# Output stage reordered on TensorE, and the scan's left factors moved from ScalarE to GpSimd

## The diff under test

In the output stage, TensorE's order within a step becomes: z projection, transposes of x1, transposes of y, output projection, logits. The output projection runs the 8 matmuls of the Fourier rows for both banks first, and waits for the copy of y (`catT`) only after them. VectorE copies `xT` before `catT`. In the scan, the left factors are made by GpSimd, one instruction for each block of 4 units (product of `lh` with four 0/1 columns of `sel`, into one of two tiles with all 128 rows), in place of ScalarE's copy of 32 rows for each unit. GpSimd's 4 weight casts of the first pass are issued in the second pass, which then has 20 of them in place of 16. The diff without the changes of tile shapes and of the host's `sel`:

```diff
@@ -273,6 +273,7 @@
                     yout = [sb("yout%d" % i, [128, D]) for i in range(NYO)]
+                    lhz.append(sb("lhz1", [128, 4, 2, 128], BF16))
         gates = sb("gates", [128, 2, NT])
@@ -632,7 +633,7 @@
 
-        C_FOUR, C_PH0, C_PH1, N_PH1 = 24, 28, 32, 16
+        C_FOUR, C_PH0, C_PH1, N_PH1 = 24, 28, 28, 20
         C_OUT = C_PH1 + N_PH1
@@ -996,7 +997,7 @@
         s_seg, s_cb = sem3("s_seg"), sem3("s_cb")
-        s_lhz, s_lz = sem3("s_lhz"), sem3("s_lz")
+        s_lhz = sem3("s_lhz")
         s_off, s_dg, s_exp, s_yd, s_mt, s_osc, s_ysum, s_ya = (sem3("s_off"), sem3("s_dg"), sem3("s_exp"), sem3("s_yd"), sem3("s_mt"), sem3("s_osc"),
@@ -1103,6 +1104,12 @@
+            def left_of(j):
+                if j >= 2:
+                    pool.wait_ge(s_seg, 8 * (j - 2) + 8)
+                pool.tensor_tensor(out=lhz[j % 2][:, :, :, :], in0=lh[:, :, j * 128:(j + 1) * 128].unsqueeze(1).to_broadcast([128, 4, 2, 128]),
+                                   in1=sel[:, 12:16].unsqueeze(2).unsqueeze(3).to_broadcast([128, 4, 2, 128]), op=ALU.mult).then_inc(s_lhz, 1)
+
@@ -1118,8 +1125,6 @@
                 pool.memset(lnX[d][:, :, 24:32], 0.0).then_inc(s_zero, 1)
-            for g in range(4):
-                pool.memset(lhz[g][:, :, :], 0.0).then_inc(s_lz, 1)
             pool.wait_ge(s_lnd, 2)
@@ -1128,13 +1133,19 @@
                 xdd_of(0, n)
-                if n % 7 == 0:
-                    cast_weights(pool, C_PH0 + n // 7 - 1, C_PH0 + n // 7)
             for n in range(3):
                 xdd_of(1, n)
+            pool.wait_ge(d_sel, 16)
+            pool.wait_ge(s_lh, 16)
+            left_of(0)
+            for i in range(NHS):
+                pool.wait_ge(d_hbw[i], hs_stores[i])
+            left_of(1)
             for j in range(32):
...
                     xdd_of(1, j + 3)
+                if 2 <= j + 1 < 32:
+                    left_of(j + 1)
                 if j >= 1:
@@ -1198,7 +1209,7 @@
                 ii = j % 4
-                pe.wait_ge(s_lhz, u + 1)
+                pe.wait_ge(s_lhz, j + 1)
                 pe.wait_ge(s_rh, 8 * (j // 4 + 1))
@@ -1206,7 +1217,7 @@
                         pe.wait_ge(s_exp, v - 2)
-                    pe.matmul(SEG[v % 3][:, :], lhsT=lhz[g][:, d, :], rhs=rh[(j // 4) % 2][d][:, :, ii * 128:(ii + 1) * 128],
+                    pe.matmul(SEG[v % 3][:, :], lhsT=lhz[j % 2][:, g, d, :], rhs=rh[(j // 4) % 2][d][:, :, ii * 128:(ii + 1) * 128],
                               start=True, stop=False)
@@ -1288,13 +1299,6 @@
                 act.copy(out=yout[j % NYO][:, g * 256:(g + 1) * 256], in_=YB[:, 128:384]).then_inc(s_yd, 1)
-
-            def left_of(u):
-                j, g = u // 4, u % 4
-                gp = slice(32 * g, 32 * g + 32)
-                if u >= 4:
-                    act.wait_ge(s_seg, 2 * (u - 4) + 2)
-                act.copy(out=lhz[g][gp, :, :], in_=lh[gp, :, j * 128:(j + 1) * 128]).then_inc(s_lhz, 1)
 
@@ -1329,10 +1333,6 @@
                 act.wait_ge(d_hbw[i], hs_stores[i])
-            act.wait_ge(s_lz, 4)
-            act.wait_ge(s_lh, 16)
-            for u in range(3):
-                left_of(u)
             for u in range(128):
@@ -1341,8 +1341,6 @@
                     act.activation(out=eb[u % 2][:, d, :], in_=SEG[v % 3][:, :], func=AF.Exp).then_inc(s_exp, 1)
-                if u + 3 < 128:
-                    left_of(u + 3)
                 if u >= 1:
@@ -1554,13 +1552,16 @@
                 pe.wait_ge(d_fq[q % 2], 16 * (q // 2 + 1))
-                pe.wait_ge(e_cat, i + 1)
                 for nb in range(2):
...
                         pe.wait_ge(e_x1, 2 * (i - 1) + nb + 1)
-                    for k in list(range(8, 12)) + list(range(8)):
-                        lh = catT[i % 2][:, k, :] if k < 8 else fq[q % 2][:, k - 8, (i % 4) * 128:(i % 4 + 1) * 128]
-                        mm = pe.matmul(bo[nb][:, :], lhsT=lh, rhs=wout[:, k, nb * 512:(nb + 1) * 512], start=(k == 8), stop=(k == 7))
+                    for k in range(4):
+                        pe.matmul(bo[nb][:, :], lhsT=fq[q % 2][:, k, (i % 4) * 128:(i % 4 + 1) * 128], rhs=wout[:, 8 + k, nb * 512:(nb + 1) * 512],
+                                  start=(k == 0), stop=False)
+                pe.wait_ge(e_cat, i + 1)
+                for nb in range(2):
+                    for k in range(8):
+                        mm = pe.matmul(bo[nb][:, :], lhsT=catT[i % 2][:, k, :], rhs=wout[:, k, nb * 512:(nb + 1) * 512], start=False, stop=(k == 7))
                     mm.then_inc(e_o, 1)
@@ -1586,13 +1587,12 @@
             for s in range(STEPS):
-                if 0 <= s - 1 < NT:
-                    turn_y(s - 1)
                 if s < NT:
...
                 if 0 <= s - 1 < NT:
+                    turn_y(s - 1)
                     project_o(s - 1)
@@ -1647,18 +1647,18 @@
             for s in range(STEPS):
+                if 0 <= s - 2 < NT:
+                    i = s - 2
+                    dve.wait_ge(e_xT, 2 * i + 2)
+                    if i >= 2:
+                        dve.wait_ge(e_lg, i - 1)
+                    copy_xT(i % 2, i)
                 if 0 <= s - 1 < NT:
...
                     dve.tensor_copy(out=catT[i % 2][:, :, :], in_=byT[:, :].bitcast(BF16).rearrange("p (k t) -> p k t", k=KC)).then_inc(e_cat, 1)
-                if 0 <= s - 2 < NT:
-                    i = s - 2
-                    dve.wait_ge(e_xT, 2 * i + 2)
-                    if i >= 2:
-                        dve.wait_ge(e_lg, i - 1)
-                    copy_xT(i % 2, i)
                 if s < NT:
@@ -2235,12 +2235,14 @@
     half, jj, rr = mrow // 12, (mrow % 12) // 4, mrow % 4
-    sel = np.zeros((128, 12), np.float32)
+    sel = np.zeros((128, 16), np.float32)
     for r in range(4):
...
     sel[:, 10], sel[:, 11] = -1.0 * (jj >= 1), -1.0 * (jj == 2)
+    for g in range(4):
+        sel[:, 12 + g] = np.arange(128) // 32 == g
     m["sel"] = sel
```

More of the change, by code:

```diff
@@ L104, in build @@
     w_eu_d = din("w_eu", [32, 128, KC, 512])
-    sel_d = din("sel", [128, 12])
+    sel_d = din("sel", [128, 16])
     w_ed_d = din("w_ed", [32, 128, 4, D])
@@ L249, in build @@
                 bq = [sb("bq%d" % i, [128, 4, 4, 128], BF16) for i in range(2)]
-                sel = sb("sel", [128, 12])
+                sel = sb("sel", [128, 16])
                 dneg = [sb("dneg%d" % i, [128, 128], BF16) for i in range(2)]
@@ L255, in build @@
                 neg = sb("neg", [128, 2, 4, 128], BF16)
-                lhz = [sb("lhz%d" % g, [128, 2, 128], BF16) for g in range(4)]
+                lhz = [sb("lhz0", [128, 4, 2, 128], BF16)]
                 xdd = [sb("xdd%d" % i, [128, D], BF16) for i in range(3)]
```

## What the kernel has to compute

```python
def ssd_scan(xd, da, bm, cm, h0):
...
    a_cs = jnp.cumsum(da, axis=2)
...
    seg = jnp.where(lower, a_lr[..., :, None] - a_lr[..., None, :], -jnp.inf)
    cb = jnp.einsum('bclgn,bcsgn->bcgls', cm, bm)
    y_diag = jnp.einsum('bcgrls,bcsgrp->bclgrp', cb[:, :, :, None] * jnp.exp(seg), xd)
...
    y_off = jnp.einsum('bcqgn,bcgrpn->bcqgrp', cm, h_in) * jnp.exp(a_cs)[..., None]
...
    y = y_f + flip(y_b) + d_skip[:, None] * xs
    y = y.reshape(b, l, D_SSD) * jax.nn.silu(z)
    return rmsnorm(y, norm_w), h_f, h_b
...
        mix_l = jnp.concatenate([y_l, fourier_mixer(f_l, w_four[layer])], axis=-1) @ w_out[layer]
        x = x + g1 * mix_l
...
        x = x + g2 * hier_moe(modulate(rmsnorm(x, norm2[layer]), sh2, sc2), w_rg[layer], b_rg[layer],
                              w_re[layer], b_re[layer], w_eg[layer], w_eu[layer], w_ed[layer])
    return rmsnorm(x, final_norm)
```

## Where the time went without the edit

| what | value |
|---|---|
| time, median of 3 runs (lowest, highest) | 2862.6 us (2855.87, 2924.4) |
| profiled execution: time, span of its slowest core | 2831.92 us, 2830.3 us |
| spans of the 8 cores | 2746.6 to 2830.3 us |
| PE, DVE, ACT, POOL busy, of the span | 70%, 50%, 42%, 37% |
| 1030 to 1130 us (scan, second pass): PE, DVE, ACT, POOL busy | 73.01, 79.33, 87.40, 64.50 us |
| the same: granted clock, DMA share | 1.00, 0.72 |
| 1410 to 1510 us (output): PE, DVE, ACT, POOL busy | 89.76, 41.29, 59.61, 53.43 us |
| the same: granted clock, DMA share | 1.00, 0.75 |
| 800 to 920 us (scan, first pass): PE busy, DMA share | 68.47 us, 0.81 |

### One profiled run, no edit

One profiled execution on the slowest core, in us unless ns is written; L12 is line 12 of the kernel. 1 busy time (PEld: TensorE's weight loads), 2 busy tenths in 40 slices (PEclk: granted clock), 3 DMA queues, 4 the chain that ended last, 5 costly groups with the idle time before them and its releaser, 6 DMA issues.

```text
span 2830.3 us, 38556 instructions; the slowest of 8 cores (2746.6 to 2830.3 us)
## 1 busy us (share of the span) xinstructions
PE 1980.5 (70%) x11654; PEld 1037.8 (37%) x11654; DVE 1404.4 (50%) x1603; ACT 1180.0 (42%) x1988; POOL 1040.3 (37%) x762
## 2 busy tenths in 40 slices
PE   6878788669936677774899896165788788889100
PEld 1454444223424344442555553122343344444000
DVE  1548899861154678781434444711232233333467
ACT  2725676411136788882566563011122222222122
POOL 1610010000265566662555552142454455554000
PEclk9998999889968899996999998577998899999655
DMA  9969979688569767659777785889999977775898
GB/s 285 307 163 178 132 142 168 138 139 238 192 172 226 196 164 200 180 134 256 204 204 233 191 214 97 189 196 234 232 253 240 226 164 175 173 234 129 250 374 355
DMA packets 220579, 578.61 MB, mean 204 GB/s; under 512 B 38744, under 2 KB 117080, under 8 KB 198624
## 3 DMA queue, kind: packets, MB, share of 16 engines
q0 software_dynamic: 68800, 242.40, 42.7%
q1 hardware_dynamic: 151584, 333.76, 37.4%
HBM read 801.25 MB, written 226.76 MB: 363 GB/s over the span
## 4 chain that ended last, share of the span: by engine, by line
PE 37%; DMA 20%; DVE 14%; issue 13%; ACT 7%; another core or an unknown queue 5%; POOL 2%; SPq 2%; DVEq 1%; ACTq 0%; POOLq 0%
PE ps_bank L1948 8%; DMA sb_Wgu<-wgu,sb_widx 5%; DMA out<-sb_of 5%; PE ps_bank L698 4%; PE ps_bank L1539 4%; DMA tok_s<-sb_tokb 3%; PE ps_bank L1967 3%; DVE sb_mt L1412 3%; DVE sb_acc L802 2%; PE ps_bank L914 2%; PE ps_bank L916 2%; DMA sb_bq<-tok_s 2%; PE ps_bank L1248 1%; DVE sb_yz L1667 1%
## 5 line engine op out<-in xcount | busy, mean ns | idle before, releaser
L1948 PE MATMUL ps_bank<-sb_Wgu,sb_hTx 128*128 128x512 bf16 x1536 | 382.0, 406 | 60.9 <-DMA sb_Wgu<-wgu,sb_widx 56.1
L802 DVE SCALAR_TENSOR_TENSOR sb_acc<-sb_pre,sb_cpar,sb_acc 128x4356 f32<-128x4356 bf16 x64 | 304.3, 4755 | 6.7
L698 PE MATMUL ps_bank<-sb_uT,sb_wcb 128*128 128x512 bf16 (+1 forms) x1152 | 262.9, 385 | 8.2 <-ACT sb_pre L747 6.8
L2022 DVE TENSOR_TENSOR sb_actb<-ps_bank,sb_sgb 128x512 bf16<-128x512 f32 x96 | 66.4, 692 | 375.1 <-PE ps_bank L1948 224.6
L1948 PEld LDWEIGHTS ps_bank<-sb_Wgu,sb_hTx 128*128 128x128 bf16 x1536 | 153.4, 103 | 253.2 <-issue 114.1
L1967 PE MATMUL ps_bank<-sb_Wd,sb_actT 128*128 128x512 bf16 x768 | 189.6, 392 | 13.0 <-DMA sb_Wd<-w_ed,sb_widx 11.2
L2013 DVE TENSOR_TENSOR sb_yblk<-ps_bank,sb_g 128x512 f32<-128x512 f32 x192 | 123.5, 685 | 145.2 <-remote 70.1
L1412 DVE TENSOR_TENSOR sb_mt<-ps_bank,sb_eb 128x1024 bf16<-128x1024 f32 x128 | 156.1, 1220 | 61.0 <-ACT sb_eb L1343 55.2
L1866 POOL DMA_INDIRECT sb_Wgu<-wgu,sb_widx x96 | 101.2, 1054 | 222.5 <-PE ps_bank L1948 104.4
L1986 ACT COPY sb_hTx<-ps_bank 128x512 bf16<-128x512 bf16 x96 | 56.1, 585 | 287.6 <-PE ps_bank L1937 188.7
L698 PEld LDWEIGHTS ps_bank<-sb_uT,sb_wcb 128*128 128x128 bf16 x1152 | 114.7, 102 | 127.6 <-issue 29.0
(11 more groups left out here) (280 smaller groups left out, 4121.1 us busy)
## 6 DMA issues: line engine op xcount, KB each, us to landing
sb_xt<-x SPq DMA_DIRECT2D x64, 512.0 KB, 9.4
wgu<-w_eg POOLq DMA_DIRECT2D x32, 1024.0 KB, 33.8
wgu<-w_eu POOLq DMA_DIRECT2D x32, 1024.0 KB, 11.3
sb_wmh<-w_mod SPq DMA_DIRECT2D x16, 1024.0 KB, 15.9
sb_tabs<-dft_tab SPq DMA_DIRECT2D x4, 4096.0 KB, 24.2
sb_xq<-tok_s SPq DMA_DIRECT2D x16, 1024.0 KB, 7.8
y_s<-sb_yout SPq DMA_DIRECT2D x32, 512.0 KB, 4.4
sb_yt<-y_s SPq DMA_DIRECT2D x32, 512.0 KB, 7.9
```

What stands on the lines that cost most here:

```text
L698: mm = pe.matmul(psA[g % 4][:, 0:n], lhsT=wb[:, kc, j * 128:(j + 1) * 128], rhs=uT[:, kc, tok0:tok0 + n], start=(kc == 0), stop=(kc == KC ...
L802: dve.scalar_tensor_tensor(out=ab[:, :], in0=pb[:, tap:tap + CL], scalar=cpar[:, cc, tap:tap + 1], in1=ab[:, :], op0=ALU.mult, op1=ALU.add ...
L1948: mm = pe.matmul(dst[:, :], lhsT=hTb[t % 2][:, kc, :], rhs=Wgu[t % NSTR][:, off + kc * 512:off + (kc + 1) * 512], start=(kc == 0), stop=(k ...
```

## Measured

The edit saved 2.5% of the run time.

The changed kernel took 2757.64 us (median of 6 runs, 2738.58 to 2813.47), the kernel before 2845.89 us beside it (median of 6 runs, 2821.51 to 2924.4). The ratio is 0.9754, with a 95% interval of 0.9708 to 0.9799: faster by 2.5%, about 70 us.

The account below looks back on a forecast made before the run. It took TensorE's wait for y to cost the output stage and ScalarE and VectorE taking turns to bound the second pass. 36 + 32 - 3 + 10 = 75 us, from 2862.6 to about 2790 us, between 2750 and 2840.

Parts of the forecast that it names:

- its four terms: Whole kernel: 36 us from the output stage, 32 from the scan's second pass, -3 for a later first factor, 10 from casts.
- TensorE's wait for y in bf16 vanishes: Output stage: transposes of y wait about 1.3 us a step; 32 x 1.3 = 42 us, of which 36 taken.
- The Fourier matmuls cover VectorE's copy of y: Output projection: the eight Fourier matmuls, 2.1 us a step, run while VectorE copies y; no separate gain given.
- VectorE's own work bounds the block: Scan, second pass: factors on GpSimd free ScalarE 1.6 us per block; 1.0 us gained from each of 32 blocks, 32 us.
- Four casts leave the first pass: Scan, first pass: TensorE waits 56.8 us for GpSimd's products, these 52.7 us for loads; fewer casts gain 10 us.
- They load the second pass, where the loads have more slack: Scan, second pass: the four moved weight casts load it more, but loads there have more slack; no cost counted.
- The first factor waits behind a product: Scan, before the first block: the first factor follows GpSimd's product that waits for a load; adds about 3 us.
- The strongest way to a slower kernel: Scan: GpSimd, 1.9 us more per block, late with factors, holds back segment matmuls; 2880 us; slower by over 2%: chance 0.04.
- eats both gains: Slower case: half a microsecond lost per unit over 128 units cancels both gains, ending at 2880 us.
- first pass with the late start: Scan, first pass and start of second: 10 us gained by moved casts, about 3 us lost to the later first factor.

## Review

### Why the prediction was right, and where it was wrong

The kernel became 2.5% faster, 70 us, near the predicted 75 us; its 2757.64 us lie near the lower end of the predicted 2750 to 2840, in part because the kernel before took 2845.89 us beside it and not the 2862.6 from which the prediction started. The main cause is the new order of the output stage: done alone, it shortened the stage from 410.6 to 361.8 us. But the sum came out through errors that cancelled; one of its four terms was wrong in its mechanism.

*TensorE's wait for y in bf16 vanishes, 36 us.* Right in mechanism, too small: 49 us. The prediction took 42 us for 32 steps of 1.3 us of idle and gave up a seventh of it for new waits. These never came; TensorE was busy for 100 of 100 us afterwards, and on core 3 a steady step fell from 13.17 to 11.74 us, so the 30 steps behind the first gained 42 us. The missing term was the first step: there the second z projection had stood behind the transposes of the first y, which waited 6.74 us for ScalarE. It now begins 4.0 us after the first and not 11.1, which is 7 us more.

*The Fourier matmuls cover VectorE's copy of y.* Right, and more important than it was given credit for. With the transposes moved but the output projection's order kept, TensorE waited 19.1 us in 200 us for that copy in place of the 20.8 us for y, and the stage gained 6 us of the 49, all of it in the first step. The copy had been hidden behind the z projection that was now ahead of it.

*Freed of the left copies (the copies that made the left factors), ScalarE is faster, VectorE's own work bounds the block, 1.0 us from each of 32 blocks, 32 us.* Wrong. With the factors on GpSimd alone the block went from 10.7 to 10.6 us and the kernel stayed where it was (ratio 1.0006). ScalarE was busy for 87.40 of 100 us and the engine VectorE waited for, but both facts did not make its sum of work the limit. The copies were done between the exponentials and the eviction of y, where ScalarE would have waited for TensorE anyway: without them this wait grew by 16.7 us in ten blocks, which is what the copies had taken (15.9 us). The block is set by a loop: `mt` on VectorE, products with x on TensorE, eviction, state copies, rows and exponentials on ScalarE, `mt` again. Moving ScalarE's rows from behind the eviction to ahead of it, same work, cut the block to 9.9 us and the second pass from 333.2 to 314.1; moving the left copies the other way raised it from 338.0 to 365.5. The warning stood in the profile before: the last blocks of the pass, which make no rows but nearly all their left copies, took 9.9 us there too (the first of them lacks, besides the rows, only GpSimd's product for a later state). Most of the 1.0 us a block was thus to be had, 0.7 us, but from another instruction. The step that failed is the reading of the row "VectorE waits 15.0 us for ScalarE's exponentials" as "ScalarE has too much work".

By the Trainium skill (Perfetto Trace Analysis, Identifying the Most-Contended Engine) the engine with the highest occupancy is the one to optimize first. Here the measurement decides otherwise: ScalarE's occupancy fell from 87.40 us in 100 (core 3) to 72.57 (core 5, factors moved alone), and the pass gained 5 of 338 us. The same page (Optimization Strategy) says to find the gaps and the semaphore behind each; with this the trace agrees, as the gap of 1.74 us ahead of the eviction showed where the copies had lain.

*Four casts leave the first pass, 10 us.* Right in mechanism, too small: moving them alone shortened the pass by 22.3 us, and GpSimd's waits for loads fell from 52.7 to 26.6 us on core 3. *They load the second pass, where the loads have more slack.* Half wrong: moving them alone cost 7 us there, in waits of up to 6.2 us (6.8 in the changed kernel) at single blocks for the loads of the stored states and the stores of y. Of the casts' gain of 22 us, 10 +- 5 reached the kernel's mean span.

*The first factor waits behind a product, 3 us.* Right: with the factors moved alone the first pass took 3.9 us more, and TensorE waited 3.6 us for the first factor.

*The strongest way to a slower kernel, GpSimd late with the factors,* did not come about: the instruction took 1.89 us as expected, and in ten blocks with the factors moved alone the segment matmuls waited 5.0 us for exponentials, 1.3 us for rows and nothing for factors. The end given for this case, 2880 us, does not follow from "eats both gains": 64 us on top of 2790 is about 2850. It takes 64 us of loss in the scan with no gain there.

The sum, expected against found: output 36 against 49; second pass 32 against -5, of which the factors +5 and the casts -7 when each was done alone; first pass with the late start 7 against 19; way to the output stage 0 against -2. That is 75 against 61 us in the stages. The spans of the cores give 69 +- 5; the 8 us between them were not traced to a cause, and lie within what the start of the program and the experts' stage vary by from core to core. The parts done alone took 44 (output), 10 (casts) and 0 us (factors) off the mean span, 54 together; whether the 15 +- 10 us to the whole are more than noise stays open.

### What to carry to other kernels

Before work is moved off a busy engine, find on which side of that engine's own wait it stands: here the work ahead of a wait for somebody else was nearly free and the work behind it lay in the loop, and one exchange of two lines (here worth 19 us of a pass of 333) tells them apart. When one wait in a pipeline is covered by reordering, look at once for what the old order had covered, and put work of known length there; here the steady step gained nothing from the first half alone and 1.4 of 13.2 us from both. Background transfers are best judged by the waits for foreground loads in the stage they leave and in the stage they enter, not by mean DMA shares.

### What the hardware showed that was not expected

The issue of a DMA by SyncE is not of fixed length. The same load of `bq` from the scan's first pass, core 6, before and after (start, duration), and before it the issue of the cast that was then in flight:

```profile
868.55 0.71 SPq L1058 DMA_DIRECT2D sb_bq<-tok_s  x1
874.69 0.58 POOL L643 DMA_DIRECT2D wgu<-w_eg  x1
878.64 9.13 SPq L1058 DMA_DIRECT2D sb_bq<-tok_s  x1
```

```profile
860.55 0.69 SPq L1059 DMA_DIRECT2D sb_bq<-tok_s  x1
```

and in the second pass after, where the casts now run beside it, on the same core:

```profile
1051.95 8.73 SPq L1063 DMA_DIRECT2D sb_CTq<-bc_s  x1
1060.77 1.11 SPq L1068 DMA_DIRECT2D sb_hbr<-hb_s  x1
...
1073.66 0.37 PE L1245 MATMUL ps_bank<-sb_hw,sb_CTq 128*128 128x256 bf16 x1 [5.35 <-DMA sb_hbr<-hb_s]
```

A load that nobody needs yet can thus hold up, in the queue of its issuer, the small ones behind it: the load of a stored state (`hbr`) that was issued at 1060.77 landed at 1073.41, and TensorE had waited 5.35 us for it. In the first pass before, the issues of `bq` from 850 to 900 us on this core took 4.46 and 9.13 us with a cast in flight (852.65 to 862.33 and 874.69 to 890.83), 0.71 and 2.05 with none. A cast does not always lengthen them: one issue took 1.57 us in the second pass before, beside a cast. The Trainium skill (Perfetto Trace Analysis, What "DMA-bound" means) says of an issuing engine's track that is full of such slices that their window is the generation of descriptors and not the movement of data; here the same instruction took 0.71 or 9.13 us, so the generation of the same descriptors alone does not explain the length. Whether the issue waited for room in a queue was not tried.

VectorE was not slowed by GpSimd's extra work: `mt` took 1220 ns before (core 3), and 1219 ns with the factors on GpSimd alone (core 5), with GpSimd busy for 81.54 in place of 64.50 us in 100. The Trainium skill (SBUF — State Buffer, Summary: rules for kernel authors) says that a VectorE operation which runs in a two-port mode, or has two inputs in SBUF while the GpSimd one reads SBUF, and the GpSimd one block each other: the second to start waits for the first. `mt` has one of its two inputs in PSUM, and the trace agrees in that it was not slowed.
